# Stick-breaking attention: a value pair between the two halves of a step's transposes, the other pairs ahead of the logits

## The chip, the cores and the metric

The program runs on one core of one Trainium2 chip. The metric is the device time of one execution in microseconds, as the median of three runs. Times inside the kernel come from one profiled execution and are counted from its first instruction.

## What is computed

The reference is one inference step of a two-layer hybrid decoder, for one prompt of 1024 tokens and eight sample tokens. The part that matters here is the attention of the odd layer. Its weights are not a softmax: each key breaks off a share beta of what the later keys have left.

```python
def sb_block(q, k, v, q_pos, k_pos, bias):
    z = (jnp.einsum('bqhd,bkhd->bhqk', q, k, preferred_element_type=jnp.float32) * (SB_HD ** -0.5)
         + bias.astype(jnp.float32)[None, :, None, None])
    mask = k_pos[None, :] < q_pos[:, None]
    log_1m = jnp.where(mask, jax.nn.log_sigmoid(-z), 0.0)
    after = lax.cumsum(log_1m, axis=3, reverse=True) - log_1m
    att = jnp.where(mask, jnp.exp(jax.nn.log_sigmoid(z) + after), 0.0)
    return jnp.einsum('bhqk,bkhd->bqhd', att.astype(v.dtype), v)
```

For the prompt there are 16 heads of width 64 and 8 blocks of 128 queries; a block sees the keys up to its own end. Each of the eight samples has one query and 4096 past keys and values, in 32 pages of 128 positions, which a page table picks out of a pool.

## The kernel before

The function sb_attention does both at once. The prompt's part is cut into 64 steps. A step is a pair of heads (i) and one block of queries (tq), and within a pair of heads the blocks come in the order 7, 0, 6, 1, 5, 2, 4, 3. So the even steps are wide, with 8, 7, 6 or 5 key blocks of 128 columns, and the odd ones are narrow, with 1 to 4. The keys are cut into chunks of 512 columns: an even step has two chunks ("halves"), the second of 4, 3, 2 or 1 blocks for each of the two heads, and an odd step has one.

Work of one step n, spread over the engines and over several passes of the loop:

- TensorE, logits(n), lines 2463 to 2478: the scores of a chunk into one of two pairs of PSUM banks (z_of), and one small matmul that masks the last block. It is issued in pass n - 2.
- ScalarE, read_logits(n), line 2404: sigmoid with the head's bias, from PSUM into beta. Pass n - 1.
- VectorE, cumulate(n) and weigh(n), lines 2342, 2346 and 2352: 1 - beta, a running product from the right, and beta times it. Pass n - 1. The semaphore att[h] tells that head h is done.
- TensorE, turn_weights(n), line 2487: transposes each 128x128 block of the weights, chunk by chunk and head by head. Pass n. The results go into two PSUM banks in turn (t_bank), so the first head of the second half needs the bank of the first head of the first half. The function free (line 2458) waits until it has been copied.
- ScalarE, take_turned(n), line 2414: copies each of these banks into attT. Pass n, behind read_logits(n + 1).
- TensorE, values(n), line 2500: weights times V. Pass n + 1.

The samples' part is laid over it by sample_plan (lines 2221 to 2235). Sample b starts at step 15b // 2, here called first. In this step ("soft") VectorE and ScalarE make the softplus of the cached logits (lines 2358, 2427, 2429, 2363), which needs other activation tables than the sigmoid, so ScalarE loads tables (ACT_TABLE_LOAD). In the next ("tri") TensorE makes prefix sums (line 2527) and waits for the softplus (csoft). Two passes after "soft" ScalarE makes the cached weights (line 2449). In the steps first + 3 to first + 8 TensorE takes the 32 value pages in 16 pairs: 3, 3, 2, 3, 3 and 2 in a step (value_pair, line 2517). At first + 9 ("column") it picks the sample's output out of the sums (line 2544). A pair is two pages, each with two matmuls of 512 columns, one for each of four column tiles of 32, all into one bank. Its pages lie in a ring of 12 slots in SBUF; SP fills them (line 2320), and waits for v_used, which the pair before in the same slots has raised.

Of the 64 steps, 48 have value pairs. Of the 32 even steps 24 have pairs, 16 of them three and 8 of them two; the same holds for the odd ones.

Each engine works strictly through the order that the Python loop writes out. On TensorE one pass is: prefix sums, values(step - 1), the first pair, turn_weights(step), the second pair, logits(step + 2), a third pair if there is one, the column. In the trace an fp32 matmul appears as two instructions, so a pair shows as x8, and a transposed block as one.

Of the kernel before, what the change touches and what calls it, by code (L numbers as in the profile page):

```python
# [2202 lines left out]
ND = len(DUOS)  # L2203
# [3 lines left out]
def chunks_of(n):  # L2207

    width = P * (DUOS[n][1] + 1)
    return [(c, min(512, width - 512 * c)) for c in range((width + 511) // 512)]  # L2210
# [27 lines left out]
def sb_attention(nc, g, d, ps, QK, V, cache_logits):  # L2238
# [5 lines left out]
    def planned(step, what):  # L2244
        return [x for x in plan.get(step, []) if x[0] == what]
# [9 lines left out]
    for step in steps:  # L2255
        for _, b in planned(step, "tri"):
            use_t(("tri", b))
            use_t(("tot", b))
        if 0 <= step < ND:
            for c, _ in chunks_of(step):  # L2260
                for h in two:
                    use_t(("att", step, c, h))
        for _, b in planned(step, "column"):
            use_t(("column", b))

    def t_bank(key):
        return T_BANK + turn[key] % 2

    with ExitStack() as mem:
# [25 lines left out]
        with phase(nc, ("z", 2), ("z_read", 2), ("broken", 2), ("scanned", 2), ("att", 2), ("t_made", 2), ("t_free", 2), ("pv", 2),  # L2295
# [159 lines left out]
            def _(pe):  # L2455
                def free(key):
                    if turn[key] >= 2:
                        pe.wait_ge(s.t_free[turn[key] % 2], turn[key] // 2)

                def done(ins, key):  # L2460
                    ins.then_inc(s.t_made[turn[key] % 2], 1)
# [15 lines left out]
                                pe.matmul(z_of(n, c, h, w)[:, w - P:w], g.blockedb[:, :], g.identb[:, :], start=False, stop=True,  # L2477
                                          skip_group_check=True).then_inc(s.z[h], 1)

                def turn_weights(n):  # L2480
                    for c, w in chunks_of(n):
                        for h in two:
                            key = ("att", n, c, h)
                            pe.wait_ge(s.att[h], n + 1)
                            free(key)
                            for k in range(w // P):
                                last = pe.transpose(ps[:, t_bank(key), k * P:(k + 1) * P],  # L2487
                                                    beta[:, n % 2, h, 512 * c + k * P:512 * c + (k + 1) * P], g.ident[:, :])
                            done(last, key)
# [15 lines left out]
                def value_pair(b, n):  # L2505
                    m = b * PAGES + 2 * n
                    if n == 0:
                        pe.wait_ge(s.catt, b + 1)
                        if b:
                            pe.wait_ge(s.pv_kept, b)  # L2510
                    for o in two:
                        pe.wait_ge(s.v_in[(m + o) % VR], 16 * ((m + o) // VR + 1))
                    for o in two:
                        at = att[:, b % 2, PAGES - 1 - (2 * n + o):1024:PAGES]
                        for half in two:
                            j = 2 * o + half
                            last = pe.matmul(ps[32 * j:32 * j + 32, PV, :], at, vring[:, (m + o) % VR, half * 512:(half + 1) * 512],  # L2517
                                             start=n == 0, stop=n == PAGES // 2 - 1, skip_group_check=True)
                    last.then_inc(s.v_used, 1)

                for step in steps:
                    pairs = [(b, n) for _, b, n in planned(step, "values")]
                    for _, b in planned(step, "tri"):
                        pe.wait_ge(s.csoft, b + 1)
                        for what, m in (("tri", g.tail), ("tot", g.ones)):
                            free((what, b))
                            done(pe.matmul(ps[:, t_bank((what, b)), :], m[:, :], L[:, :], start=True, stop=True), (what, b))
                    if 0 <= step - 1 < ND:
                        values(step - 1)
                    for b, n in pairs[:1]:  # L2530
                        value_pair(b, n)
                    if 0 <= step < ND:
                        turn_weights(step)
                    for b, n in pairs[1:2]:
                        value_pair(b, n)
                    if 0 <= step + 2 < ND:
                        logits(step + 2)
                    for b, n in pairs[2:]:
                        value_pair(b, n)
                    for _, b in planned(step, "column"):  # L2540
                        pe.wait_ge(s.pv_kept, b + 1)
                        free(("column", b))
                        for k in range(DT):
                            last = pe.matmul(ps[:, t_bank(("column", b)), k * SBH:(k + 1) * SBH], pvk[:, (k % 4) * P:(k % 4 + 1) * P],
                                             sel[:, k // 4, :], start=True, stop=True)
                        done(last, ("column", b))
# [108 lines left out]
```

## Time and profile before

| | us |
|---|---|
| median of three runs | 4224.23 |
| lowest and highest run | 4219.63, 4225.45 |
| span of the profiled execution | 4220.5 |
| stage of sb_attention in it | about 2551 to 3066 |

| engine, whole program | busy us | share |
|---|---|---|
| TensorE, matmuls | 3659.1 | 87% |
| TensorE, weight loads | 3039.1 | 72% |
| VectorE | 1798.4 | 43% |
| ScalarE | 1024.3 | 24% |
| GpSimd | 1127.3 | 27% |

The profiled execution has no time of its own but its span, from its first to its last instruction; the runs' times are those of the whole execution, and their median is 3.7 us longer. The mean granted clock of TensorE over the span is 0.919 of full speed (2.4 GHz); it takes the values 1.0 and 0.5 (1.2 GHz) in turn. The value pages are 256 reads of 512 KB in this stage. An engine's idle time in the rows below stands in square brackets, with what ended it; "issue" is time in which it waited for nothing that the profile shows.

### The profile page before, as it was taken

To read this page: it belongs to the slowest core of one execution; us is meant where nothing else is said; L and a number is where in the kernel's file an instruction comes from. 1 tells how busy PE (TensorE), PEld (TensorE's weight loads), DVE (VectorE), ACT (ScalarE), POOL (GpSimd) and SP (SyncE) were. 2 spreads that over 40 slices of the span, in tenths; PEclk is the share of its full clock that TensorE was granted. 3 is DMA by queue.
4 is the path that set the end of the run, shared out by engine and by line. 5 is a ranking of instruction groups with operands and counts; after the bars stand their busy time and mean duration, and the time that the engine had idled before them with its cause. 6 is when DMAs were issued, how large, how long until landed. Compare 5 with 4: busy or idle time off the path is not lost. (4 is left out here: it accounts for less than half of the span.)

```text
span 4220.5 us, 65582 instructions
## 1 busy us (share of the span) xinstructions
PE 3659.1 (87%) x27496; PEld 3039.1 (72%) x27496; DVE 1798.4 (43%) x1979; ACT 1024.3 (24%) x1494; POOL 1127.3 (27%) x641
## 2 busy tenths in 40 slices
PE   7991776778788799999999996889987889999998
PEld 6981665568656388888868993444486579999998
DVE  2009655452351377777761015666623531111112
ACT  2113222211230211111112114555512321111111
POOL 2215221111110177778752100000011122222221
PEclk9995877889898799999999998989998999999999
DMA  3100000002315677777752126767623111111111
GB/s 121 48 26 8 7 5 7 8 5 81 125 42 208 236 235 248 245 237 243 243 185 64 43 64 258 278 257 286 260 81 131 39 40 46 46 51 46 46 50 62
DMA packets 323645, 496.75 MB, mean 118 GB/s; under 512 B 24206, under 2 KB 219035, under 8 KB 322840
## 3 DMA queue, kind: packets, MB, share of 16 engines
q1 hardware_dynamic: 208256, 423.22, 28.3%
q10 hardware_dynamic: 115096, 69.29, 5.5%
q8 instruction: 225, 3.69, 0.4%
q14 instruction: 68, 0.56, 0.0%
HBM read 465.80 MB, written 26.68 MB: 117 GB/s over the span
## 5 line engine op out<-in xcount | busy, mean ns | idle before, releaser
L574 POOL TENSOR_TENSOR w_lo<-w_raw,w_hi 128x1024 fp32r<-128x1024 f32 (+1 forms) x136 | 317.1, 2333 | 900.3 <-ACT w_hi L619 896.6
L426 POOL TENSOR_TENSOR w_lo<-w_raw,w_hi 128x1024 fp32r<-128x1024 f32 (+1 forms) x78 | 168.3, 2161 | 1350.1 <-ACT w_hi L404 1350.1
L725 PE MATMUL ps<-h_ffn_hi,w_hi 128*128 128x344 f32 (+1 forms) x1760 | 444.1, 350 | 8.1 <-POOL h_ffn_lo L311 5.7
L725 PE MATMUL ps<-h_ffn_lo,w_hi 128*128 128x344 f32 (+1 forms) x1760 | 442.6, 349 | 0.0
L725 PE MATMUL ps<-h_ffn_hi,w_lo 128*128 128x344 f32 (+1 forms) x1760 | 441.0, 348 | 0.0
L619 ACT ACTIVATE w_hi<-w_raw 128x1024 fp32r<-128x1024 f32 (+1 forms) x136 | 140.7, 1036 | 1202.2 <-PE ps L725 1201.6
L613 POOL TENSOR_TENSOR k_ring<-k_ring,query_rows 128x1024 f32<-128x1024 f32 x160 | 398.6, 2516 | 5.1 <-DMA k_ring<-in_cache_sb_k 5.1
L663 DVE TENSOR_REDUCE cache_logits<-k_ring 128x16 f32<-128x1024 f32 x256 | 307.9, 1220 | 134.8 <-POOL k_ring L613 131.5
L725 PEld LDWEIGHTS ps<-h_ffn_hi,w_hi 128*128 128x128 f32 x1760 | 310.1, 189 | 44.1 <-issue 12.7
L725 PEld LDWEIGHTS ps<-h_ffn_lo,w_hi 128*128 128x128 f32 x1760 | 312.2, 189 | 27.7
L725 PEld LDWEIGHTS ps<-h_ffn_hi,w_lo 128*128 128x128 f32 x1760 | 309.3, 188 | 27.8
L725 PE MATMUL ps<-hidden_hi,w_hi 128*128 128x344 f32 (+1 forms) x880 | 221.1, 349 | 7.2 <-DVE hidden_lo L677 6.4
L725 PE MATMUL ps<-hidden_lo,w_hi 128*128 128x344 f32 (+1 forms) x880 | 220.9, 348 | 0.0
L725 PE MATMUL ps<-hidden_hi,w_lo 128*128 128x344 f32 (+1 forms) x880 | 220.7, 348 | 0.0
L683 DVE TENSOR_TENSOR residual<-ps,residual 128x1024 f32<-128x1024 f32 (+1 forms) x96 | 116.7, 1225 | 240.1 <-PE ps L725 240.1
L675 DVE TENSOR_TENSOR hidden_pair<-ps,hidden_pair 128x1024 f32<-128x1024 f32 (+1 forms) x44 | 54.0, 1227 | 372.4 <-PE ps L725 372.4
L725 PEld LDWEIGHTS ps<-hidden_hi,w_hi 128*128 128x128 f32 x880 | 154.6, 188 | 23.4 <-DVE hidden_lo L677 7.1
L2346 DVE TENSOR_TENSOR_SCAN unbroken<-unbroken,ones 128x128 f32<-128x128 f32 (+7 forms) x128 | 166.3, 1340 | 0.0
L725 PEld LDWEIGHTS ps<-hidden_lo,w_hi 128*128 128x128 f32 x880 | 155.1, 188 | 13.9
L725 PEld LDWEIGHTS ps<-hidden_hi,w_lo 128*128 128x128 f32 x880 | 154.7, 188 | 13.9
L2517 PE MATMUL ps<-v_ring,cache_weights 128*32 128x512 f32 x1024 | 150.0, 657 | 1.9 <-ACT cache_weights L2449 1.9
L2487 PEld LDWEIGHTS ps<-ident,beta 128*128 128x128 f32 x576 | 65.8, 148 | 103.8 <-issue 75.4
(510 smaller groups left out, 6733.3 us busy)
## 6 DMA issues: line engine op xcount, KB each, us to landing
k_ring<-in_cache_sb_k SPq DMA_DIRECT2D x256, 512.0 KB, 4.4
v_ring<-in_cache_sb_v SPq DMA_DIRECT2D x256, 512.0 KB, 6.4
w_raw<-in_w_ffn_gate ACTq DMA_DIRECT2D x44, 512.0 KB, 5.7
w_raw<-in_w_ffn_up ACTq DMA_DIRECT2D x44, 512.0 KB, 5.3
w_raw<-in_w_ffn_down ACTq DMA_DIRECT2D x40, 512.0 KB, 4.5
w_raw<-in_w_in_ab SPq DMA_DIRECT2D x22, 512.0 KB, 3.9
ahead_w<-in_w_ffn_gate SPq DMA_DIRECT2D x5, 2048.0 KB, 19.8
ahead_w<-in_w_ffn_up SPq DMA_DIRECT2D x5, 2048.0 KB, 19.8
```

The source lines that it names most:

```text
L426: pool.tensor_tensor(W[m % 2].lo[:, :, :], raw[m % 2][:, :, :], W[m % 2].hi[:, :, :].bitcast(F32), ALU.subtract).then_inc(s.w_low, 1)
L574: eng.tensor_tensor(block_of(W[j % 2].lo, j), block_of(raw[j % 2], j), block_of(W[j % 2].hi, j).bitcast(F32), ALU.subtract).then_inc(s.w_l ...
L613: pool.tensor_tensor(kring[:, m % KR, :], kring[:, m % KR, :], qrows[:, m // PAGES % 2, :], ALU.mult).then_inc(s.pool_prod, 1)
L619: act.activation(block_of(W[j % 2].hi, j), block_of(raw[j % 2], j), ACT.Copy).then_inc(s.w_high, 1)
L663: dve.tensor_reduce(Z[:, b % 2, PAGES - 1 - p:512:PAGES], kring[:, m % KR, :].rearrange("p (h c) -> p h c", c=HD), AX.X, ALU.add).then_inc ...
L675: dve.tensor_tensor(split(whole), out_of(FIRST_PRODUCT[j]), split(gate), ALU.mult).then_inc(s.hid_raw, 1)
L683: dve.tensor_tensor(x, out_of(q), x, ALU.add).then_inc(s.added, 1)
L725: last = pe.matmul(ps[:, (q % slots) * nb + n, 0:w], wp, xp[:, n * w:(n + 1) * w], start=k == 0 and a == 0, stop=k == kt - 1 and a == 2)
L2346: dve.tensor_tensor_scan(back, back, g.ones[:, 0:1].to_broadcast([P, W]), 1.0, ALU.mult, ALU.mult).then_inc(s.scanned[h], 1)
L2487: last = pe.transpose(ps[:, t_bank(key), k * P:(k + 1) * P], beta[:, n % 2, h, 512 * c + k * P:512 * c + (k + 1) * P], g.ident[:, :])
L2517: last = pe.matmul(ps[32 * j:32 * j + 32, PV, :], at, vring[:, (m + o) % VR, half * 512:(half + 1) * 512], start=n == 0, stop=n == PAGES / ...
```

## The change

turn_weights gets a second argument, the half to be transposed. On TensorE a pass is now: prefix sums, values(step - 1), first pair, first half of the transposes, second pair, second half, third pair, logits(step + 2), column. In an odd step the second half is empty, so that there the second and third pair follow each other. The order on the other engines, the banks, the semaphores and their counts stay.

```diff
-                def turn_weights(n):
-                    for c, w in chunks_of(n):
+                def turn_weights(n, part):
+                    for c, w in chunks_of(n)[part:part + 1]:
                         for h in two:
...
                     for b, n in pairs[:1]:
                         value_pair(b, n)
                     if 0 <= step < ND:
-                        turn_weights(step)
+                        turn_weights(step, 0)
                     for b, n in pairs[1:2]:
+                        value_pair(b, n)
+                    if 0 <= step < ND:
+                        turn_weights(step, 1)
+                    for b, n in pairs[2:]:
                         value_pair(b, n)
                     if 0 <= step + 2 < ND:
                         logits(step + 2)
-                    for b, n in pairs[2:]:
-                        value_pair(b, n)
```

## Rows read from the trace of the kernel before

**Rows 1.** The stage by windows: busy us of each engine, PEclk, DMA share, GB/s.
```profile
2551.00:3066.00 515.00, 443.72 (x3408) 232.68 (x3408) 339.88 (x456) 272.44 (x502) 0.00 (x0) 0.91 0.71 266
```

**Rows 2.** Waits from 2570 to 3072: engine, line, releaser: us, times, longest.
```profile
ACT att_t L2414 <- PE ps L2487: 133.8, 89, 5.9
...
PE ps L2487 <- ACT att_t L2414: 26.7, 36, 5.2
```

**Rows 3.** Order in time, step 14: start us, us, engine, line, operation.
```profile
2676.99 1.09 PE L2487 MATMUL ps<-ident,beta 128*128 128x128 f32 x8
...
2678.43 0.30 PE L2487 MATMUL ps<-ident,beta 128*128 128x128 f32 x1 [0.34 <-ACT att_t L2414]
...
2679.15 1.12 PE L2517 MATMUL ps<-v_ring,cache_weights 128*32 128x512 f32 x8
2679.25 0.28 ACT L2414 ACTIVATE att_t<-ps 128x128 f32<-128x128 f32 x1 [0.21 <-PE ps L2487]
...
2679.55 1.28 ACT L2427 ACT_TABLE_LOAD   x1
```

**Rows 4.** Order in time, TensorE: steps 7 and 33 (one half), 56 (two).
```profile
2618.74 1.09 PE L2487 MATMUL ps<-ident,beta 128*128 128x128 f32 x8
2619.76 1.14 PE L2517 MATMUL ps<-v_ring,cache_weights 128*32 128x512 f32 x8
...
2836.07 0.44 PE L2487 MATMUL ps<-ident,beta 128*128 128x128 f32 x2
2836.44 1.12 PE L2517 MATMUL ps<-v_ring,cache_weights 128*32 128x512 f32 x8
...
3022.13 1.09 PE L2487 MATMUL ps<-ident,beta 128*128 128x128 f32 x8
...
3024.62 1.13 PE L2517 MATMUL ps<-v_ring,cache_weights 128*32 128x512 f32 x8
```

**Rows 5.** Order in time, step 22: the second half waits for a softplus.
```profile
2739.49 1.09 PE L2487 MATMUL ps<-ident,beta 128*128 128x128 f32 x8
...
2743.56 1.50 ACT L2414 ACTIVATE att_t<-ps 128x512 f32<-128x512 f32 x3
...
2744.30 0.94 PE L2487 MATMUL ps<-ident,beta 128*128 128x128 f32 x2 [3.72 <-ACT att_t L2414]
...
2745.17 1.98 PE L2517 MATMUL ps<-v_ring,cache_weights 128*32 128x512 f32 x8
...
2747.08 1.23 PE L2471 MATMUL ps<-sb_qk 64*128 64x512 f32 x2
```

**Rows 6.** Order in time, step 30: pair, logits of step 32, sigmoid.
```profile
2810.61 1.71 PE L2517 MATMUL ps<-v_ring,cache_weights 128*32 128x512 f32 x8
...
2812.25 3.05 PE L2471 MATMUL ps<-sb_qk 64*128 64x512 f32 x8
...
2814.42 0.69 ACT L2404 ACTIVATE beta<-ps,sb_bias 128x512 f32<-128x512 f32 x1 [3.42 <-PE ps L2471]
```

**Rows 7.** Order in time: from the logits of step 58 to its transposes.
```profile
3025.68 1.77 PE L2471 MATMUL ps<-sb_qk 64*128 64x512 f32 x8
...
3026.90 2.21 ACT L2404 ACTIVATE beta<-ps,sb_bias 128x512 f32<-128x512 f32 x4 [1.03 <-PE ps L2471]
...
3028.67 1.17 DVE L2342 TENSOR_SCALAR unbroken<-beta 128x896 f32<-128x896 f32 x2 [5.67 <-ACT beta L2404]
...
3033.59 2.07 DVE L2352 TENSOR_TENSOR beta<-beta,unbroken 128x896 f32<-128x896 f32 x2
...
3035.32 1.09 PE L2487 MATMUL ps<-ident,beta 128*128 128x128 f32 x8
```

**Rows 8.** Windows: idle before step 38's prefix sums, and the stretch around it.
```profile
2872.50:2874.30 1.80, 0.00 (x0) 0.00 (x0) 1.80 (x3) 0.23 (x1) 0.00 (x0) 1.00 1.03 412
2852.00:2889.50 37.50, 32.19 (x267) 16.02 (x260) 28.59 (x35) 23.04 (x41) 0.00 (x0) 1.00 0.86 328
```

**Rows 9.** The page DMAs, line 2320: issue to landing.
```profile
DMA to landing us min/median/max: 3.4/6.4/9.4
```

## The prediction

> **What bounds the kernel now.** I read first the busy time of the attention stage, then its waits, then the order in time, step by step, with TensorE, ScalarE and VectorE side by side. The stage runs from about 2551 to 3066 us of the span. In these 515 us TensorE is busy for 443.7 us at a mean granted clock of 0.91 [rows 1]. The reader should see that it is the busiest engine and still idle or at half clock often enough that no engine is "the" bound. The waits name the one that the change aims at: the transposes of line 2487 wait 26.7 us, 36 times, for ScalarE's copy of line 2414 [rows 2]. The two T banks hold one transposed half each; the second half of an even step can't start until ScalarE has emptied the bank of the first.
>
> The order in time shows what ends each stretch. I followed it backwards from the last step, at each point to whatever ended last. Inside a sample's value steps the chain is TensorE itself (values, pair, transposes, pair, logits, pair). Where the softplus of a sample falls in (steps 7, 15, 22, 30, 37, 45, 52) and where its column is made (9, 16, 24, 31, 39, 46, 54) the chain leaves TensorE: it goes logits, sigmoid on ScalarE, scan and product on VectorE, or through ScalarE's table loads. So a saving counts only where the chain is on TensorE, and only until the chain leaves it. This is why the idle total is not the forecast.
>
> **The change, part by part. 1. The pair between the halves.** An even step has two halves, 24 of the 32 even steps have value pairs, and each of these has at least two. In step 14 the transposes start at 2676.99 and the pair behind them at 2679.15, which is 2.16 us for ten blocks; the second half waits 0.34 us for ScalarE, and its second head again [rows 3]. What the same work takes without a wait comes from steps with one half: 8 blocks take 1.02 us from start to the next start (2618.74 to 2619.76), 2 blocks 0.37 (2836.07 to 2836.44), so 0.108 us a block and 0.15 us fixed [rows 4]. After the change the first half takes 1.02 and the second 0.37, with a pair between. A pair takes 1.06 us to the next start (3024.62 to 3025.68 [rows 4, 7]), longer than the 0.77 us from the end of the first half until both copies are through, so the wait is covered. Saved: 2.16 - 1.39 = 0.77 us where the second half has 2 blocks, and 2.49 - 2.04 = 0.45 us where it has 8 [rows 4]; 4 and 6 blocks lie between, read in the same way at 0.66 and 0.54. The fixed 0.15 us is counted twice in the new order, so the extra change of operation is paid in these numbers.
>
> **2. Where a pair falls into a long wait.** In steps 22, 30 and 52 ScalarE is busy with a softplus (exp, log, three table loads) when the first half is done, and the second half waits 3.72 us in step 22 [rows 5]. Here the pair runs inside the wait, and a whole pair is saved. In step 22 it ran at half clock (1.91 us, 2745.17 to 2747.08), but the third pair moves into its place at the same clock, and leaves behind 1.05 us at full clock: saved 1.05. Step 52 is the same, 1.05. Step 30 has no third pair: the logits start at 2810.61 and not at 2812.25, saved 1.64 [rows 6].
>
> **3. The later half for ScalarE.** Where the chain goes from the second half through its copy into the table load of the softplus (steps 14, 36, 44; 2679.25 and 2679.55 in [rows 3]) the pair between the halves is on the path. The first half ends 1.02 us after its start, the pair adds 1.05, the second half 0.44: 2.51 where it was 2.23 (2679.22 less 2676.99), a loss of 0.28 in step 14. With four blocks it is 0.39 in steps 36 and 44. The savings of the same steps go to idle time.
>
> **4. The third pair ahead of the logits.** 32 steps have a third pair. In the 16 odd ones the logits of an odd step wait 1.05 us longer; VectorE takes them only after the wide even step, and in the steps concerned the odd step's weights are ready 4.7 us or more before their transposes: cost 0. In the 16 even ones the loop is logits, sigmoid, scan, product, transposes two steps later. In step 58 it reads: logits at 3025.68, sigmoid at 3026.90, 1 - beta at 3028.67 after 5.67 us of idling for it, product from 3033.59 (first head done at 3034.66, second at 3035.66), transposes at 3035.32 [rows 7]. The second head is needed 0.54 us after the start, so the margins are 0.66 and 0.20 us and the loop gets 1.05 longer: step 58 loses 0.85, which takes what steps 56 and 58 save (0.45 and 0.54, with the pair inside): together about 0. In the other loops the margin is larger: I find 1.18 to 1.4 us in 28, 42 and 50, and 2 us and more elsewhere, so they hold, three of them narrowly. One more has no margin at all: the logits for step 30 go straight into sigmoid, scan and softplus, and cost 1.05 against the 1.20 saved in 26 and 28.
>
> **5. Two pairs back to back.** In the 16 odd steps pairs 2 and 3 now touch, with no other kind of matmul between. The trace has no such place. Bounds: nothing, or the fixed 0.15 us of [rows 4] each; 9 of these steps are on the chain; I take half, 0.7 us in all (0 to 1.4).
>
> **6. Queues.** SP issues a page's DMA when its pair's slots are free. Pages land 3.4 to 9.4 us after issue [rows 9], and by my pairing of landings and pairs none lands later than 3.3 us before its use; a pair moves ahead by 1 to 3 us only where its page has been there for 3.4 us and more. Cost 0. If that cover were gone, TensorE would wait in the last pairs of each sample, which it does nowhere now.
>
> **The sum, by sample:** step 4 0.59; steps 8, 10, 12 and 14: 0.45 + 0.49 + 0.66 - 0.28 = 1.32; steps 18, 20, 22: 0.48 + 0.66 + 1.05 = 2.19; steps 26, 28, 30: 1.20 - 1.05 + 1.64 = 1.79; steps 34, 36: 0.2 - 0.39 = -0.2; steps 38, 40, 42, 44: 0.77 + 0.44 + 0.54 - 0.39 = 1.36; steps 48, 50, 52: 0.39 + 0.54 + 1.05 = 1.98; steps 56 and 58 0, step 60 0.66. (Steps 10, 18, 34 and 48 start late or at half clock, so their own rows are used.) That is 9.7 us, with part 5 10.4 us. The profiled span is 4220.5 us and goes to 4210.1; the median of the runs stands 3.7 us above the span, so 4224.2 goes to about 4214.
>
> **A rule against the change.** The matmuls of a pair are 128*32 tiles, the transposes 128*128, the logits 64*128 [rows 3, 7]. The new order makes one more change of tile shape in each of 24 even steps and one fewer in 16 odd ones. The Trainium skill (TensorEngine Tiling (Array Packing), Tiling Modes) says that a change of tiling mode, not merely of tile, drains the engine. If that drain were not in my 0.15 us, some 16 even steps on the chain would pay it once more and the result would be near 4217; by the rows it is in there, since each group of [rows 4] has such a change on both sides.
>
> **The rivals.** (a) Clock spared. After the 3.72 us wait TensorE runs at half clock [rows 5]. With a pair inside them the waits of steps 22, 30 and 52 are 1.05 us shorter, and the clock may not fall (it stayed at full after 1.8 us of idling [rows 8]): the pair, then 1.91 instead of 1.05, and the logits, 3.27 in step 30 [rows 6] against 1.99 at full clock, would give back some 2 us, 1 us and 1 us: 4210. The Trainium skill (TensorE: Matmul & The Clock Gate, Part 1) says the clock follows how busy the engine has lately been; the row of the 3.72 us wait agrees. (b) Clock lost and margins gone. TensorE reaches step 38's prefix sums earlier while VectorE is no earlier, so its idle time before them grows from 1.8 to 2.9 us. After 1.8 us the clock stayed at full until 2889.5 [rows 8]; before step 46 the same idling was 2.9 us and half clock followed, in which the prefix sums, the values and the first transposes took 2.9 us more than in step 38. With the narrow loops of steps 28, 42 and 50 binding by some 0.8 us each, 4219. (c) Slower: the logits become the loop. If the margins are not what I read, every even step with three pairs pays 1.05 and saves about 0.6: 16 x 0.42 = 6.7 us lost, the 8 two-pair steps save 4.8, the three table-load places cost 1.1, and with TensorE waiting more the clock falls at three more places (2.9 + 1.7 + 1.7): 9.3 us slower, 4233.5. It decides from the point at which the product ends after TensorE has reached the transposes, 0.20 us away in step 58 and 2 us away in most. (d) It does nothing: if ScalarE, delayed by the later second half, holds the sigmoid of the next step back each time, TensorE's saving turns into a wait for logits, 4224. Against it: the sigmoid waits for TensorE in most even steps (1.03 us in step 58 [rows 7]).
>
> **How the numbers follow.** Forecast as summed 0.60, (a) 0.12, (b) 0.18, (c) 0.06, (d) 0.04. What a measurement of this kernel can tell from no change is about 0.2%, 8.4 us, so the border of "faster" is 4215.8, close to the forecast. The forecast case scatters by some 4 us (the bounds of part 5, the half-clock stretches that fall elsewhere) and is faster in two thirds of its share: 0.40, with (a) 0.52. Slower by that much is (c) alone, 0.06, and the rest, 0.42, is no change. The range reaches from 4207, beyond (a), to 4223, beyond (b); (c) and (d) are left out.
>
> **What would show it.** Right: the wait of line 2487 for line 2414 falls from 26.7 us to some 12 (what is left are the softplus waits, each 1.05 shorter, and the eight even steps without pairs); the even steps 12, 20 and 28 are 0.66 us shorter from transposes to logits, less the third pair; waits for the product appear at step 58 and hardly elsewhere. Wrong: waits of line 2487 for line 2352 well above the present level, in many even steps (then c); more or fewer stretches at half clock than the twelve that I count between 2600 and 3066 us (a, b); pairs waiting for a DMA.

## The result, and the profile after

| | before | after |
|---|---|---|
| median, us | 4223.85 (4 runs) | 4206.45 (4 runs) |
| lowest and highest | 4219.63, 4225.45 | 4204.36, 4212.92 |
| ratio, with its 95% interval | | 0.996 [0.9945, 0.9974] |
| span of the profiled execution | 4220.5 | 4211.2 |

The change makes the kernel 17.4 us faster in these runs. The forecast was 10, and its range ended at 4207, so the result lies 0.55 us below it. The changed kernel was run in three more sets, and their medians are 4213.27, 4204.02 and 4209.44. All 25 of its runs together have the median 4209.82 (4201 to 4223), and 115 runs of the kernel before have 4222.87. The gain of the pooled medians is 13.1 us, with an interval (by resampling the runs as if they all came from one set) from 10.2 to 15.6. So the first four runs overstate it, most likely. Two runs far off the rest stand outside the ratios: one of the kernel before (12281 us), and one of the split alone below (4454.3 us), which ran at a granted clock of 0.795.

Ahead of any step, the stage as a whole. The first line is the same window as in [rows 1], the second begins and ends some microseconds outside this kernel's stage; columns as in [rows 1].

```profile
2551.00:3066.00 515.00, 441.37 (x3424) 234.79 (x3424) 339.29 (x456) 274.09 (x506) 1.95 (x7) 0.90 0.72 269
2554.00:3056.50 502.50, 440.19 (x3408) 233.91 (x3408) 339.29 (x456) 271.66 (x502) 0.00 (x0) 0.90 0.72 273
```

TensorE has the same 3408 matmuls in 502.5 us as before in 515, and its granted clock is no higher: 0.90 where it was 0.91. In the first window GpSimd already shows seven instructions, because the next part of the program has begun. The waits after, over the same stretch as [rows 2]:

```profile
ACT att_t L2414 <- PE ps L2487: 124.7, 99, 5.4
...
PE ps L2487 <- ACT att_t L2414: 17.8, 14, 5.2
...
PE ps L2527 <- DVE cache_soft L2363: 17.4, 4, 5.9
...
PE ps L2487 <- DVE beta L2352: 7.5, 10, 2.0
```

The wait that the change aims at goes from 26.7 us in 36 places [rows 2] to 17.8 in 14. Three more profiles of the kernel before have 20.8 to 26.3 us there, and three more of the changed one 17.5 to 17.8. The transposes wait no longer for VectorE's product than they did, 7.5 us in 10 places; the same view of the kernel before has 8.6 in 11. One wait has grown, that of the prefix sums of steps 8, 16, 38 and 46 for the softplus. Before it was:

```profile
PE ps L2527 <- DVE cache_soft L2363: 13.4, 4, 4.5
```

In every profile of either kernel it repeats within 0.1 us: 4.1, 4.5, 1.8 and 2.9 us in these four steps before, 5.1, 6.0, 3.1 and 3.2 after. So 4 us of what TensorE saves ahead of them come back as idling.

Step 14 shows how the first wait shrinks (order in time, as [rows 3]):

```profile
2677.68 1.09 PE L2487 MATMUL ps<-ident,beta 128*128 128x128 f32 x8
2678.38 1.09 ACT L2414 ACTIVATE att_t<-ps 128x512 f32<-128x512 f32 x2 [1.17 <-PE ps L2487]
...
2678.71 1.14 PE L2517 MATMUL ps<-v_ring,cache_weights 128*32 128x512 f32 x8
...
2679.77 0.44 PE L2487 MATMUL ps<-ident,beta 128*128 128x128 f32 x2
...
2680.14 0.45 ACT L2414 ACTIVATE att_t<-ps 128x128 f32<-128x128 f32 x2 [0.68 <-PE ps L2487]
...
2680.14 1.13 PE L2517 MATMUL ps<-v_ring,cache_weights 128*32 128x512 f32 x8
2680.60 1.28 ACT L2427 ACT_TABLE_LOAD   x1
```

ScalarE's two copies run from 2678.38 to 2679.47, under the pair, and the second half starts at 2679.77 without a wait. Transposes and the pair between them now take 2.46 us to the start of the next pair (2677.68 to 2680.14). Before it was 2.16 for the transposes and 1.05 for a pair, 3.21 in all [rows 3]. That is 0.75 saved. The price is on ScalarE: the table load starts 2.92 us after the transposes' start, and before it was 2.56 (2679.55 less 2676.99 [rows 3]).

The long wait of step 22 (as [rows 5]), and the clock behind it in two windows (columns as in [rows 1]):

```profile
2739.22 1.12 PE L2517 MATMUL ps<-v_ring,cache_weights 128*32 128x512 f32 x8
...
2743.21 0.30 PE L2487 MATMUL ps<-ident,beta 128*128 128x128 f32 x1 [2.87 <-ACT att_t L2414]
...
2743.97 1.12 PE L2517 MATMUL ps<-v_ring,cache_weights 128*32 128x512 f32 x8
...
2745.02 3.64 PE L2471 MATMUL ps<-sb_qk 64*128 64x512 f32 x8
```

```profile
2743.20:2745.00 1.80, 1.60 (x10) 0.55 (x10) 1.80 (x2) 0.90 (x3) 0.00 (x0) 1.00 1.02 407
2745.00:2748.60 3.60, 3.60 (x13) 1.07 (x9) 2.07 (x4) 1.27 (x2) 0.00 (x0) 0.53 1.03 412
```

The second pair runs inside the wait, which is 2.87 us instead of 3.72 [rows 5]. The third pair, behind the wait, is at full clock, and the clock falls with the logits.

The logits' loop at step 58 (as [rows 7]):

```profile
3023.76 0.70 PE L2471 MATMUL ps<-sb_qk 64*128 64x256 f32 x4
...
3025.39 2.07 DVE L2352 TENSOR_TENSOR beta<-beta,unbroken 128x896 f32<-128x896 f32 x2
...
3026.51 0.65 PE L2487 MATMUL ps<-ident,beta 128*128 128x128 f32 x4 [0.41 <-DVE beta L2352]
...
3027.52 0.66 PE L2487 MATMUL ps<-ident,beta 128*128 128x128 f32 x4 [0.35 <-DVE beta L2352]
```

Both heads of step 58 now wait for VectorE's product. Last, the prefix sums before step 38 (as [rows 8]; TensorE, order in time, then a window):

```profile
2868.38 2.07 PE L2527 MATMUL ps<-cache_soft,tail 128*128 128x512 f32 x2 [3.14 <-DVE cache_soft L2363]
2870.24 1.65 PE L2527 MATMUL ps<-cache_soft,ones 128*128 128x512 f32 x2
2871.83 0.88 PE L2500 MATMUL ps<-att_t,residual 128*64 128x128 f32 x12
```

```profile
2868.40:2873.60 5.20, 5.20 (x24) 2.06 (x24) 5.20 (x8) 1.19 (x2) 0.00 (x0) 0.70 1.00 396
```

The idling before them has grown from 1.80 us [rows 8] to 3.14, and half clock follows, where there was none. The page DMAs take a little longer than in [rows 9], with no pair waiting for one:

```profile
DMA to landing us min/median/max: 3.3/7.0/10.8
```

**A ruler for the rest.** The time from the start of one step's transposes to the start of the next's can be read for each of the 62 intervals from step 1 to step 63. Four profiles of each kernel were taken. In the mean the stage, from first to last scan, takes 501.6 us before and 491.4 after. In 36 intervals both kernels repeat within 0.1 us. The other 26 scatter by up to 2.8 us within one kernel, most of them with the place where the clock falls. The repeating ones differ by 9.6 us in sum, the scattering ones by 0.2 in the mean. Some of the intervals stand in the table below.

The two parts are not independent: four repeating intervals (from steps 6, 14, 36 and 44) are 0.77, 0.75, 0.66 and 0.66 us shorter, and the scattering ones right behind them (7 to 8, 15 to 16, 37 to 38, 45 to 46), with the prefix sums, are 0.7, 1.3, 2.2 and 1.9 us longer in the mean. Nor is the clock spared as a whole: between the transposes of steps 1 and 63 the kernel before is at half clock for 68.3, 44.4, 44.4 and 68.3 us (mean 56), the changed one for 71.7, 61.4, 54.6 and 68.3 (mean 64). The table (us; "before" and "after" list all four profiles where they differ by more than 0.1):

| steps | before | after | split, third pair behind the logits | split, third pair ahead in odd steps |
|---|---|---|---|---|
| 12 to 13 | 7.33 | 6.68 | 6.69 | 6.67 |
| 13 to 14 | 6.04 | 5.85 | 6.04 | 5.84 |
| 14 to 15 | 8.69 | 7.94 | 7.94 | 7.93 |
| 22 to 23 | 16.22 15.53 15.55 16.51 | 14.69 15.93 14.68 14.74 | 15.70 | 14.68 |
| 26 to 31 | 40.0 | 38.84 | 36.14 | 36.15 |
| 30 to 31 alone | 12.27 | 12.51 | 9.62 | 9.84 |
| 37 to 38 | 9.87 | 12.51 12.46 10.97 12.51 | 10.98 | 10.98 |
| 42 to 43 | 7.87 | 7.51 | 7.32 | 7.34 |
| 57 to 59 | 12.62 | 13.10 | 12.08 | 12.07 |

### The profile page after: what moved, and what is told of

It is laid out like the page before. It is cut to its first block and busy times, and to the rows that moved or that the text cites. A ratio compares the mean times of both kernels' runs of the same rounds, so it can differ in the third digit from the quotient of the medians.

```text
span 4211.2 us, 65582 instructions
## 1 busy us (share of the span) xinstructions
PE 3659.4 (87%) x27496; PEld 3044.2 (72%) x27496; DVE 1797.0 (43%) x1979; ACT 1023.6 (24%) x1494; POOL 1129.1 (27%) x641
## 5 line engine op out<-in xcount | busy, mean ns | idle before, releaser
L725 PEld LDWEIGHTS ps<-h_ffn_hi,w_hi 128*128 128x128 f32 x1760 | 310.3, 189 | 44.2 <-issue 12.7
```

The costliest lines, as they stand in the source:

```text
L725: last = pe.matmul(ps[:, (q % slots) * nb + n, 0:w], wp, xp[:, n * w:(n + 1) * w], start=k == 0 and a == 0, stop=k == kt - 1 and a == 2)
```

## The experiments

Four groups of runs, each on one chip with runs of the kernel before beside them. All numbers are medians of runs; the ratio to the kernel before carries its 95% interval. The diffs of the split alone and of the long waits are shown against the kernel before, with the second argument of turn_weights already there.

**The two parts apart.** First the split alone, with the third pair left behind the logits, then the third pair alone, with the transposes left whole.

```diff
                     for b, n in pairs[1:2]:
                         value_pair(b, n)
+                    if 0 <= step < ND:
+                        turn_weights(step, 1)
                     if 0 <= step + 2 < ND:
                         logits(step + 2)
                     for b, n in pairs[2:]:
                         value_pair(b, n)
```

> The second pair goes between the halves, the third stays behind the logits. Theory (the chain of the forecast): all hidden stalls and hidden pairs stay, 9.7 us; the loops of step 30 (1.05) and step 58 (0.99) lose nothing; the 1.8 us of the pairs back to back are gone. Sum 11.7 us faster than before, within 1 us of the changed kernel. Rival (the third pair ahead of the logits is what brings the gain): at most 5 us faster than before.

Measured: 4206.98 us, ratio 0.9961 [0.9948, 0.9974], that is 16.5 us (11 to 22), at the upper side of what was expected.

```diff
                     for b, n in pairs[1:2]:
                         value_pair(b, n)
-                    if 0 <= step + 2 < ND:
-                        logits(step + 2)
                     for b, n in pairs[2:]:
                         value_pair(b, n)
+                    if 0 <= step + 2 < ND:
+                        logits(step + 2)
```

> The third pair goes ahead of the logits, the transposes stay in one piece. Theory: 9 x 0.20 = 1.8 us gained by pairs back to back (in even steps too pairs 2 and 3 touch here, about 8 more x 0.20 = 1.6), 1.05 lost in the loop of step 30 and 0.85 in that of step 58: 0 to 2 us faster, not to be told from no change. Rival (the logits become the loop in all 16 even steps with three pairs): 5 us and more slower, with waits of the transposes for the product well above those of before. Rival (the third pair brings the gain): 10 us faster.

Measured: 4224.97 us, ratio 1.0009 [0.9998, 1.002]. The split brings all of the gain, the moved third pair none. The changed kernel itself, in the same set:

> The changed kernel once more, timed more often, to settle the size of the gain and to get a second profile. If the forecast's mechanism is right and only its size was off (hidden stalls and hidden pairs 9.7 us, pairs back to back 9 x 0.20 = 1.8 us, seen in the first profile at every odd step with three pairs), the median stands 11 to 13 us below the kernel before. If the half-clock stretches are what made the first runs 17 us faster, they fall elsewhere in every execution, and the difference stays near 17 us only if the new order leaves fewer of them: less time at half clock in this profile's stage than the 68 us of the kernel before between 2600 and 3066 us.

Measured: 4213.27 us, ratio 0.9973 [0.9963, 0.9984], span 4213.1. It is 6 us slower than the split alone in the same set, though the two intervals overlap.

**Which third pairs help.** The split with the third pair ahead of the logits in odd steps only, and then in even steps only.

```diff
-                    for b, n in pairs[2:]:
+                    for b, n in (pairs[2:] if step % 2 else []):
                         value_pair(b, n)
                     if 0 <= step + 2 < ND:
                         logits(step + 2)
+                    for b, n in ([] if step % 2 else pairs[2:]):
+                        value_pair(b, n)
```

> The changed kernel, but the third pair goes ahead of the logits in odd steps alone and stays behind them in even steps. Theory: it has the gain of both parts and the loss of neither, 9.7 + 1.8 + 1.05 + 0.99 = 13.5 us faster than before and 2 us faster than the changed kernel; the transposes of steps 42, 50 and 58 wait no longer for the product. Rival (clock scatter decides): no order among the changed kernel, the split alone and this one.

Measured: 4205.03 us, ratio 0.9955 [0.9941, 0.9968], span 4203.3. That is 19 us (13.5 to 25), where 13.5 were expected.

> The changed kernel, but the third pair goes ahead of the logits in even steps alone; in odd steps it stays behind them, so that no two pairs touch there. Theory: against the changed kernel only the 9 x 0.20 = 1.8 us of the pairs back to back are gone, 9 us faster than before. Rival (the third pair ahead in odd steps costs what the even loops were blamed for): as fast as the kernel with the third pair ahead in odd steps alone, 19 us.

Measured: 4207.82 us, ratio 0.997 [0.9958, 0.9982], span 4202.8. That is 12.7 us (8 to 18), between the 9 expected and the rival's 19, and tells neither from the other. The odd and the even steps differ in the trace more clearly than in the times. For this, one more execution of the split alone:

> A second look at the kernel with the split alone, for a profile at the usual clock. Theory: even steps with pairs are shorter by 0.45 to 0.77 us, odd steps with three pairs are as long as before, and steps 28, 30, 42, 50 and 58 show no wait of the transposes for the product that the kernel before doesn't show.

Measured: one run, 4205.72 us, span 4204.0; its intervals stand in the table above. With the third pair behind the logits in even steps, step 58 has no wait for the product (order in time, odd steps only):

```profile
3013.61 2.07 DVE L2352 TENSOR_TENSOR beta<-beta,unbroken 128x896 f32<-128x896 f32 x2
...
3014.24 1.12 PE L2517 MATMUL ps<-v_ring,cache_weights 128*32 128x512 f32 x8
...
3015.30 1.09 PE L2487 MATMUL ps<-ident,beta 128*128 128x128 f32 x8
```

The eight transposes run through in 1.09 us, and steps 57 to 59 take 12.07 us instead of 13.10. In step 30 the two kernels differ more. First the changed kernel, then odd steps only (order in time):

```profile
2805.60 0.30 PE L2487 MATMUL ps<-ident,beta 128*128 128x128 f32 x1 [2.85 <-ACT att_t L2414]
...
2806.32 3.50 PE L2471 MATMUL ps<-sb_qk 64*128 64x512 f32 x8
```

```profile
2803.51 0.30 PE L2487 MATMUL ps<-ident,beta 128*128 128x128 f32 x1 [1.84 <-ACT att_t L2414]
...
2804.23 1.99 PE L2471 MATMUL ps<-sb_qk 64*128 64x512 f32 x8
```

The third pair of step 28, ahead of the logits of step 30, makes sigmoid and softplus about 1 us later. So the wait is 2.85 us instead of 1.84, and the clock falls behind the longer one: the logits take 3.50 us instead of 1.99. Together it is 2.67 us in this one step (12.51 against 9.84).

**The long waits.** The split in steps 22, 30 and 52 only, and then in all but these; the third pair stays behind the logits in both.

```diff
+                SPLIT, BOTH = (22, 30, 52), ()
...
                         turn_weights(step, 0)
+                    if 0 <= step < ND and step not in SPLIT:
+                        turn_weights(step, 1)
                     for b, n in pairs[1:2]:
                         value_pair(b, n)
+                    if 0 <= step < ND and step in SPLIT:
+                        turn_weights(step, 1)
```

> Only the transposes of steps 22, 30 and 52 are split around the second pair; everything else is as before. Theory (a whole pair hides in each long wait): 1.05 + 1.64 + 1.05 = 3.7 us faster. Rival (the shorter waits also keep the clock up behind them, which is where the surplus over the sum comes from): 3 us and more on top, so 7 us or more faster, with shorter half-clock stretches behind these three steps.

Measured: 4210.64 us, ratio 0.9974 [0.9965, 0.9983], that is 11 us (7 to 15). Three steps out of 24 bring, by the medians, more than half of the whole, though the intervals of this run and of the next overlap. By the trace, 22 to 23 takes 12.95 us (mean before 15.95), 30 to 31 9.62 (12.27), and 52 to 53 14.87 (16.34): 7.1 us, where pairs alone were to give 3.7. The surplus of 3.4 goes with a clock that didn't fall: steps 22 and 30 have no half clock in this profile, where the kernel before has 3.4 to 6.8 us of it in each. The whole stage takes 492.0 us, 9.6 less than the mean before; the 2.5 beyond the 7.1 lie within the scatter of the other intervals.

> The counterpart of the kernel that splits steps 22, 30 and 52 alone: all other steps are split around the second pair, these three are not, and the third pair stays behind the logits everywhere. Theory (hidden stalls are worth what the chain says): 0.59 + 1.32 + 1.14 + 1.20 - 0.2 + 1.36 + 0.93 + 1.65 = 8.0 us faster; with the 11 us measured for the three steps alone the split as a whole comes to 19, where 17 was measured. Rival (the three long waits are all there is): within 3 us of the kernel before.

Measured: 4213.26 us, ratio 0.9983 [0.9974, 0.9992], 7 us (3 to 11), as expected. The next run asks for the clock by itself. The kernel before, with repeated score matmuls between the halves of these three steps (they write scores that the real ones write again later; nothing is moved):

```diff
                     for c, w in chunks_of(n):
+                        if c and n in (22, 30, 52):
+                            keep_busy(n + 2, {22: 3, 30: 2, 52: 4}[n])
...
+                def keep_busy(n, times):
+                    for _ in range(times):
+                        for h in two:
+                            r = slice(64 * h, 64 * h + 64)
+                            pe.wait_ge(s.z_read[h], Z_BASE[n] - 1)
+                            pe.matmul(z_of(n, 0, h, 512), QK[r, DUOS[n][0], DUOS[n][1] * P:(DUOS[n][1] + 1) * P],
+                                      QK[r, DT + DUOS[n][0], 0:512], start=True, stop=True)
```

> The order of before, nothing moved. Between the halves of steps 22, 30 and 52 TensorE repeats matmuls of 512 columns into the bank that the next logits will overwrite (3, 2 and 4 repetitions of about 1 us for both heads), which is less than it waits there. This hides no pair, it only keeps the engine at work. Theory (some 7 of the 11 us that splitting these three steps brought come from the clock that no longer falls behind the waits): 4 to 8 us faster, full clock in steps 22, 30 and 52 behind the wait. Rival (the gain is the hidden pairs, the rest is scatter): 0 to 1 us slower.

Measured: 4218.93 us, ratio 0.9997 [0.9987, 1.0006], span 4222.7. Step 22 in it (TensorE, order in time; its lines are numbered otherwise, L2498 is the repeated matmul, L2489 the transpose and L2527 the pair):

```profile
2747.44 2.85 PE L2498 MATMUL ps<-sb_qk 64*128 64x512 f32 x12
2751.24 0.30 PE L2489 MATMUL ps<-ident,beta 128*128 128x128 f32 x1 [0.95 <-ACT att_t L2414]
...
2751.96 1.14 PE L2527 MATMUL ps<-v_ring,cache_weights 128*32 128x512 f32 x8
2753.02 1.99 PE L2471 MATMUL ps<-sb_qk 64*128 64x512 f32 x8
```

The pair behind the wait takes 1.14 us and not 1.98, the logits 1.99 and not 3.21 as in the profile before. Steps 22, 30 and 52 have no half clock in this profile and take 14.01, 10.68 and 14.72 us, 5.2 less than the mean before, with nothing moved. So in the trace the idling is what lets the clock fall there. The stage as a whole shows less: 497.1 us, where the mean of the four profiles before is 501.6 but two of them have 497.6. In the times the gain of 4 to 8 us isn't there: the interval allows at most 5.5. This run misses its expectation, and why the times don't show what the trace shows is open.

**A better order.** The odd-step version, with both the second and the third pair between the halves of steps 22 and 52, and steps 14, 36 and 44 not split:

```diff
+                SPLIT, BOTH = [n for n in range(ND) if n not in (14, 36, 44)], (22, 52)
...
-                    for b, n in pairs[1:2]:
+                    for b, n in pairs[1:3 if step in BOTH else 2]:
```

> The split with the third pair ahead in odd steps alone, and two changes more: in steps 22 and 52 both the second and the third pair run inside the long wait, and steps 14, 36 and 44 are not split, since there the second half is on the path into ScalarE's table loads. Theory: against the kernel with the third pair ahead in odd steps alone (19 us faster than before as measured) another 2 x 1.05 + 0.28 + 0.39 + 0.39 = 3.2 us, so 22 us faster than before. Rival (the waits of steps 14, 36, 44 were not on the path): 21 us. Rival (clock): with still less idling behind steps 22 and 52, 24 us or more.

Measured: 4200.01 us, ratio 0.9949 [0.9935, 0.9962], span 4201.6. Steps 22 to 23 take 13.34 us, 52 to 53 14.18, and 36 to 38 18.26 where the odd-step version has 18.70. Its stage is no shorter (482.9 us against 482.6), so the 5 us between the two rest on the times alone, and their intervals overlap. Then the same kernel with keep_busy ahead of the prefix sums of steps 8, 16, 38 and 46, where TensorE waits for a softplus:

```diff
+                    if step in (8, 16, 38, 46):
+                        keep_busy(step + 2, {8: 3, 16: 3, 38: 1, 46: 2}[step])
```

> The version chosen from the experiments so far, with such repeated matmuls also ahead of the prefix sums of steps 8, 16, 38 and 46 (3, 3, 1 and 2 repetitions), where TensorE waits 2 to 4.5 us for the softplus. Theory (waits bring the clock down, and the prefix sums and what follows run at half clock): another 3 to 6 us faster than the chosen version, which is 21.5 us faster than before, so 25 to 27 us. Rival (the clock falls there in any case): 21 to 22 us, or less if a repetition overruns the wait.

Measured: 4193.72 us (4190 to 4199), ratio 0.9938 [0.9925, 0.9952], span 4188.4. It has the lowest median of all, about 26 us below the kernel before by its ratio. The windows of step 8's prefix sums, first without the repeated matmuls, then with them:

```profile
2623.00:2628.20 5.20, 0.10 (x2) 0.00 (x0) 5.20 (x5) 0.96 (x3) 0.00 (x0) 0.84 1.03 408
2628.20:2633.60 5.40, 5.35 (x20) 2.71 (x20) 4.45 (x10) 1.19 (x2) 0.00 (x0) 0.52 0.68 272
```

```profile
2617.80:2620.60 2.80, 2.80 (x14) 1.06 (x12) 2.80 (x3) 0.91 (x3) 0.00 (x0) 1.00 1.02 403
2620.60:2623.00 2.40, 0.04 (x3) 0.01 (x1) 2.40 (x3) 0.00 (x0) 0.00 (x0) 1.00 1.03 410
2623.00:2626.00 3.00, 3.00 (x24) 1.59 (x28) 3.00 (x6) 1.19 (x2) 0.00 (x0) 1.00 1.03 411
```

After 5.15 us of idling the prefix sums and what follows ran at half clock (0.52). With 2.8 us of the wait filled, the other 2.35 left the clock at 1.00, and the interval from step 7 to step 8 falls from 15.27 us to 12.77. From step 15 to 16 it falls from 13.60 to 10.92. Both are shorter than in any other profile here. The other two filled waits bring nothing: 37 to 38 and 45 to 46 take 9.88 and 8.80 us in both kernels, and neither has half clock there without the repeated matmuls either.

**Repeats, for the scatter.** The kernel before as it is:

> The kernel before once more, for a second profile of it. The step times at full clock should repeat within some 0.05 us. If the half-clock stretches follow from the order alone, the same places and 68 us come back; if they also depend on where the chip's clock stands when the stage begins, places or lengths differ, and the stage differs from the 507 us of the first profile by the same amount divided by two.

Measured: 4223.14 us, ratio 1.0 [0.9989, 1.001], span 4210.6. Its profile is 9.9 us shorter than the first one of the same kernel: 9.0 of it lie in the stage, where it is at half clock for 44.4 us instead of 68.3. Half of the 23.9 us between them would be 12, so the expected rule fits only roughly. A last set took both kernels twice more, unchanged:

> The changed kernel again. If the sum of the chain with 0.20 us for each pair back to back holds (11.5 us), the median stands 10 to 13 us below the kernel before; if the first four runs were typical, 15 us and more. In the profile all steps that run at full clock repeat within 0.05 us, and the rest of the stage differs from the other profiles of this kernel by up to 5 us.

Measured: 4204.02 us, ratio 0.9955 [0.9941, 0.9968], that is 19 us (13.5 to 25), more than the sum's 10 to 13.

> The kernel before again, for a third profile. Its stage took 506.6 and 497.6 us in the two so far, with 68 and 44 us at half clock. If the clock explains this difference, the third profile lies on the same line: about half a microsecond less stage for each microsecond less at half clock, between 497 and 508 us.

Measured: 4221.06 us, ratio 0.9995 [0.9986, 1.0005].

> The changed kernel once more, as the run two before this one: the median 10 to 13 us below the kernel before if the sum holds, 15 and more if the first four runs were typical. The new half-clock stretch ahead of step 38 that both its profiles show (12.5 us for the step instead of 9.9) is there again if it follows from the order, and absent in some if it is chance.

Measured: 4209.44 us, ratio 0.9967 [0.9956, 0.9978], that is 14 us (9 to 19). The half-clock stretch ahead of step 38 is there again, and was absent in the set before (10.97 us), so the order alone doesn't fix it.

> The kernel before once more, for a fourth profile: stage between 497 and 508 us, step 38 in 9.9 us at full clock as in the profiles before if that follows from the order.

Measured: 4222.71 us, ratio 0.9993 [0.9983, 1.0002]. Two sets of the changed kernel on one chip, back to back, have medians 5.4 us apart. In the last set the kernel before has the stage at 497.6 and at 504.6 us, and the changed one at 486.8 and at 492.5, so that a single pair of profiles can show anything from 5 to 18 us.

## Why the prediction was wrong, by its steps

**The step that failed: the width of the range, "The forecast case scatters by some 4 us", and with it one term of the sum.** That width was laid around one sum and one execution. Four sets of the changed kernel have medians from 4204.0 to 4213.3, 9 us apart, and two of the four lie below the range's end of 4207. Resampling four runs at a time out of the 25 gives medians from 4204 to 4214, 15 in 100 of them below 4207. The term is part 5, taken at 0.7 us and measured at 1.8; this 1.1 alone is more than the 0.55 by which the range was missed. (The loop into step 30 in part 4, taken at 1.05 and measured at 2.67, errs the other way.) The forecast itself, 4214, is 4 us above the pooled median of 4209.8, and the gain of 10.4 lies just inside the pooled interval of 10.2 to 15.6. The other 3.4 us, down to 4206.45, are the draw of the first four runs.

**Part 1, the pair between the halves: held.** Forecast 0.77, 0.66, 0.54 and 0.45 us with 2, 4, 6 and 8 blocks in the second half. Measured 0.75 (14 to 15), 0.65 (12 to 13), 0.54 (26 to 27) and 0.45 (56 to 57, where three profiles after take 9.04 us and two before 9.49; the others take some 0.6 us more at full clock too, for a reason that stays open). So the extra change of tile shape was in the 0.15 us, and the rule weighed against the change didn't come out. The waits went to 17.8 and not to "some 12": what the softplus leaves behind is longer than I read it.

**Part 2, a pair inside a long wait: in the mean as forecast in two places, with luck in it.** The means over four profiles fall by 0.94 us at step 22 and 1.04 at step 52 (forecast 1.05 each), but each of these intervals scatters by 1.2 us within one kernel, and the reading that the third pair would take the second's place at the same half clock was wrong (1.12 us in step 22, full clock). Step 30 should have saved 1.64 and lost 0.24. The saving is there when the third pair stays behind the logits (9.62 against 12.27, 2.65 with the clock), so part 4 ate it.

**Part 3, the later half for ScalarE: mis-sized.** I took 0.28 us for step 14. It is 0.36: the rows have both small copies back to back ahead of the table load now, where only the second was left after the transposes before. What it costs can't be read alone: 15 to 16 is 1.3 us longer in the mean (12.19 to 13.48), with clock in it. Not splitting step 14 left it at 13.60, so most of the 1.3 isn't this. Step 36 can be read, since steps 36 to 38 are at full clock both with the split (18.70, odd steps only) and without it (18.26): a loss of 0.44 us, where 0.39 was forecast.

**Part 4, the third pair ahead of the logits: right at step 58, mis-sized elsewhere.** At 58 the two halves' savings of 0.54 and the loop's loss together were to make about 0 from step 56 on; steps 56 to 59 take 22.10 before and 22.14 after in these same profiles, and 21.09 in the odd-step version. Steps 28 and 36 held. Steps 42 and 50, called narrow but holding, wait for the second head and lose 0.18 each (7.51 against 7.33). The loop into step 30 costs 2.67 and not 1.05, since the clock falls with it. So the third pair ahead of the logits in even steps is a loss in the trace: odd steps only has its stage at 482.6 us in its one profile, the changed kernel at 486.8 to 493.9. The times lean the same way by 4.8 us (4205.03 against 4209.82), which is less than the sets of the changed kernel differ among themselves.

**Part 5, two pairs back to back: mis-sized.** I took 0.7 us in all, with bounds of 0 and 0.15 for one. It is 0.18 to 0.22 us in each of eleven repeating intervals, and 1.8 us in the nine places that the forecast counted on the chain. Step 13 of both kernels (TensorE, order in time), before and after:

```profile
2671.76 1.12 PE L2517 MATMUL ps<-v_ring,cache_weights 128*32 128x512 f32 x8
2672.81 1.13 PE L2471 MATMUL ps<-sb_qk 64*128 64x512 f32 x4
```

```profile
2672.64 1.98 PE L2517 MATMUL ps<-v_ring,cache_weights 128*32 128x512 f32 x16
2674.55 1.13 PE L2471 MATMUL ps<-sb_qk 64*128 64x512 f32 x4
```

One pair takes 1.05 us to the next start, two take 1.91 and not 2.10. The saving vanishes in every kernel in which the two pairs don't touch (6.04 in the table). With this term right the sum is 11.5.

**Part 6, queues: held.** Pages land up to 10.8 us after issue, and TensorE waits for none.

**The rivals.** (a) and (b) were given 0.12 and 0.18 as if one of them would come true. Both did in part, against each other. (a) is weak in the changed kernel: step 22 is at half clock for 6.8, 3.4, 3.4 and 6.8 us in the four profiles before and for 3.4, 6.8, 3.4 and 3.4 after, and in the rows above its third pair is at full clock, though the logits then are not. It is clear where the third pairs stay behind the logits: step 30 is then at full clock altogether, and the split of three steps alone gives 7.1 us in the trace, close to the 3.7 and some 4 of this rival. (b): the idling before step 38 grew to 3.14 us where 2.9 was forecast, and the interval grew from 9.87 to 12.5 us in three of four profiles. The fourth is at full clock there and takes 10.97, so 1.1 of the 2.6 us is the idling and 1.5 the clock, whose price was put at 2.9. The three other waits for a softplus grew as well (4 us in all), which the rival didn't name. Its narrow loops cost 0.18 each and not 0.8, in 42 and 50. The sign given for (a) and (b), another number of half-clock stretches than twelve, came out too: the first profile of the changed kernel has 14 of them from 2600 us to the end of the stage, of 68.3 us together as before. The Trainium skill (TensorE: Matmul & The Clock Gate, Part 1) lets the clock follow how busy the engine has lately been; the windows of step 8 above, 1.00 after 2.35 us of idling behind matmuls and 0.52 after 5.15 us, agree. (c), the slower kernel, has its mechanism, transposes that newly wait for the product, in steps 42, 50 and 58 alone. (d) is out: TensorE's saving is in the repeating intervals.

**Right in direction, and in the total partly by luck.** The 9.6 us of the repeating intervals are not the forecast's sum, though the numbers are close: they hold the savings of steps 6, 14, 36 and 44, which the forecast gave to idle time and which the intervals behind pay back. Grouped like the forecast, the mean profiles give this (us saved, from the transposes of one step to those of another):

| steps | 4 to 8 | 8 to 16 | 16 to 24 | 24 to 32 | 32 to 38 | 38 to 46 | 46 to 54 | 54 to 63 | sum |
|---|---|---|---|---|---|---|---|---|---|
| forecast, without part 5 | 0.6 | 1.3 | 2.2 | 1.8 | -0.2 | 1.4 | 2.0 | 0.7 | 9.7 |
| mean of four profiles | 0.8 | 1.6 | 3.1 | 1.3 | 0.8 | 0.4 | 1.7 | 0.7 | 10.3 |

With part 5 the forecast is 10.4. The totals agree, while single samples miss by up to 1.0 us either way, and some of them scatter by 3 to 4 us within one kernel. What is open is why the gain in the times (13.1, pooled) is larger than in the mean profile (10.2), with four profiles of each kernel whose stages spread by 7 to 9 us. They are compatible, no more.

## What to carry to other kernels

Put short, ready work between two operations of which the second waits for a buffer, and put it first where the wait is longest: there it saves its own time and may save the clock behind it as well. Look also at the waits that come next: four of them grew by 4 us here, and half clock can follow. Don't move work ahead of a producer (here the logits) in the steps where its consumer chain has little margin; the same move was worth 0.20 us in an odd step and cost up to 2.67 in an even one. Where the clock is granted in two levels, measure the scatter of one kernel in several profiles before giving a range: one profile doesn't say what its clock would do next time.

## What was unexpected of the hardware

- Two groups of matmuls of the same tile shape (128*32) that touch save 0.20 us of the 2.10 that they take apart, more than the 0.15 us fixed in a group of transposes. The Trainium skill (TensorEngine Tiling (Array Packing), Tiling Modes) says that a change of mode drains the engine; the trace agrees, since the new order has one such change less there. No run separates this drain from other costs of going from one group to the next.
- The clock's levels fall differently from one execution to the next: the same kernel before was at half clock from step 1 to step 63 for 68.3, 44.4, 44.4 and 68.3 us, with stages of 506.6, 497.6, 497.6 and 504.6.
- Matmuls whose results are thrown away can shorten what follows: with two waits of 5 us before the prefix sums filled in part, the intervals of steps 7 and 15 fell by 2.50 and 2.68 us in the one profile taken. The kernel then had 4193.72 against 4200.01 us, with the stage 8.9 us shorter, but the intervals of the ratios overlap, and in the kernel before the same means had no gain in the times that can be told from none.
